# Retention heads: the gated output is turned in 32x32 blocks by VectorE and carried between partitions by SyncE's transfers, instead of being transposed on TensorE

## The chip, the core and the metric

The kernel runs on one core of a Trainium2 chip. The metric is device time in microseconds (us) of one execution. The kernel before takes 1221.31 us (median of 3 runs, 1220.66 to 1221.42).

## What is computed

A trunk of two layers on 256 tokens of width 2048: a retention layer (8 heads, key width 256, value width 512), a sparse-attention layer, and a final norm, all in float32. The change lies in the retention layer. For each head, per token (cut from the reference):

```python
    mu = jnp.mean(o, axis=-1, keepdims=True)
    var = jnp.mean(jnp.square(o - mu), axis=-1, keepdims=True)
    o = (o - mu) * lax.rsqrt(var + EPS)
    ...
    y = jax.nn.silu(gate.astype(jnp.float32)) * o
    return y.astype(h.dtype) @ w_out
```

The product with `w_out` needs y with the 512 columns of a head on the partitions, while y is made with the 256 tokens on the partitions. So each head's y (two tiles of 128 tokens by 512 columns) has to be transposed: eight blocks of 128x128.

## The kernel before

Every engine has its own hand-written program, and semaphores order them. Weights come in chunks of 1 MB (128 partitions, 4 rows of 512 values), numbered n in the order of use. For each chunk:

- SyncE (`sp`, function `chunk`) waits until VectorE has split chunk n-4, and issues two transfers into one of four slots of `w_raw`.
- ScalarE (`high`) rounds the chunk into `w_hi`, as soon as it has landed and TensorE is done with chunk n-4.
- VectorE (`low`) makes `w_lo`, the rest.
- TensorE multiplies: three products for each block, of high and low parts.

A retention head h from 1 on is 16 steps, c = 0 to 15, each one chunk: 0 to 3 give q and k transposed (`chunk_T`, into the four accumulator banks at once), 4 to 7 give v, 8 to 11 the gate, and 12 to 15 multiply the y of head h-1 with `w_out` (`out_chunk`). Head 0 has only twelve chunks and no output steps. So head 1's steps 0 to 3 are chunks 12 to 15, and its step 4 is chunk 16; head 2's step 0 is chunk 28. At step c ScalarE and VectorE prepare the chunk of step c+3 (`ahead`), and then do what else stands at that step. Heads 1 to 6 are a hardware loop.

What surrounds y:

- Step 12 (step 11 in head 0): VectorE subtracts the mean and multiplies with the gate (`head_y`, into `y_sb`, which is the memory of `silu_gate`). ScalarE scales by the deviation and raises `y_ready`.
- Step 0 of the next head: TensorE transposes (`transpose_y`, L1274, into the banks side2 and side3). ScalarE copies them into `yT_hi` (`high_yT`, L593), and VectorE makes `yT_lo` (`low_yT`, L881) and raises `yT_done`.
- Step 3 of the next head: ScalarE (`take_low`, L587) and VectorE (`take_T`, L842) empty the four accumulator banks of q and k, 1 to 4 in that order. TensorE waits for the first of them before it begins step 4, `bank_free(...)`.
- Step 4: TensorE waits for `yT_done` before the scores, which use bank side2.
- Steps 12 to 15: VectorE adds each output step to the residual (`add_residual`, L829); this frees the banks that the next head's step 0 fills.

Each engine works strictly in its program's order, so whatever stands behind a wait is late with it.

Of the kernel before, what the change touches and what calls it, by code (L numbers as in the profile page):

```python
# [25 lines left out]
F32 = mybir.dt.float32  # L26
# [5 lines left out]
P = 128  # L32
EPS = 1e-6
COLS = 512
KPC = 4
# [3 lines left out]
BRANCHES = 3  # L39
CMP_LEN, CMP_STRIDE = 32, 16  # L40
RET_HEADS = 8
NSA_HEADS = 16


def known(n, value):

    return type(n) is int and n == value


def trunk(nc, x, x_cols, columns, ret_w_in, ret_w_out, nsa_w_in, cmp_w1_k, cmp_w2_k,  # L50
# [30 lines left out]
    with ExitStack() as ctx:  # L81
# [3 lines left out]
        def sem(name):  # L85
            return ctx.enter_context(nc.semaphore(name))
# [44 lines left out]
        with ExitStack() as first_layer:  # L131
# [10 lines left out]
            sT_hi = early("sT_hi", [P, 3 * P], F32R)  # L142
            sT_lo = early("sT_lo", [P, 3 * P], F32R)
        y_sb = silu_gate

        with ExitStack() as sparse_part:
            def aside(name, shape, dt=F32):
# [78 lines left out]
        side_read = sem("side_read")  # L226
        y_ready = sem("y_ready")
        yT_psum, yT_hi_done, yT_done = sem("yT_psum"), sem("yT_hi_done"), sem("yT_done")

        rstd_row_psum, rstd_row_ready = sem("rstd_row_psum"), sem("rstd_row_ready")  # L230
        both_made, half_psum, half_ready = sem("both_made"), sem("half_psum"), sem("half_ready")
# [62 lines left out]
        def nsa_uses(g):  # L294
            return tuple(u if known(g, 0) else u + 4 * g - 2 for u in NSA_USES)
# [21 lines left out]
            return SCORES_AFTER[g].get(c - 1) if c else SCORES_AFTER[g - 1].get(11) if g else None  # L317

        FIRST_SCORES = 4 * KV_GROUPS - 3
        NSA_TAIL_USES = tuple(u + 3 for u in nsa_uses(G - 1))  # L320

        def out_projected(g):
# [29 lines left out]
        def _(sp):  # L352
# [19 lines left out]
            def first_inputs():  # L372
# [27 lines left out]
                for n in range(len(PIECES), 12):  # L400
# [7 lines left out]
                            sp.dma_start(res[:, t, :], x_rows[:, t, :]).then_inc(rows_in[t], 16)  # L408
                    chunk(n // RING, s, by_rows(s, ret_in, KPC * j, 2 * D if kind == "v" else 4 * D))

            def ret_inputs(h):
                q = ret_q(h)
                for s in range(RING):
                    chunk(q, s, by_columns(s, ret_in, KPC * s, h * DK, D + h * DK))
                for s in range(RING):
                    chunk(q + 1, s, by_rows(s, ret_in, KPC * s, 2 * D + h * COLS))
                for s in range(RING):
                    chunk(q + 2, s, by_rows(s, ret_in, KPC * s, 4 * D + h * COLS))

# [101 lines left out]
        def _(act):  # L521
# [65 lines left out]
                    act.copy(low_part[m % 3], parts[m][:, S:2 * S]).then_inc(low_copied, 1)  # L587

            def high_yT(h):
                act.wait_ge(yT_psum, h + 1)  # L590
                to = last_head_yT[0] if known(h, H - 1) else yT_hi
                for i in range(2):
                    act.copy(to[:, 2 * i:2 * i + 2, :], side[2 + i][:, :].rearrange("p (a b) -> p a b", a=2)).then_inc(yT_hi_done, 1)  # L593

# [190 lines left out]
        def _(dve):  # L785
# [82 lines left out]
            def head_y(h):  # L868
# [5 lines left out]
                                                   op0=ALU.subtract, op1=ALU.mult)  # L874
                ins.then_inc(side_read, 1)

            def low_yT(h):
                hi, lo = last_head_yT if known(h, H - 1) else (yT_hi, yT_lo)
                for i in range(2):
                    dve.wait_ge(yT_hi_done, 2 * h + i + 1)  # L880
                    ins = dve.tensor_tensor(lo[:, 2 * i:2 * i + 2, :], side[2 + i][:, :].rearrange("p (a b) -> p a b", a=2),  # L881
                                            hi[:, 2 * i:2 * i + 2, :].bitcast(F32), ALU.subtract)
                ins.then_inc(yT_done, 1)

            def retention(h):
                first = known(h, 0)
                q = ret_q(h)
                for c in range(3 if first else 0, 12 if first else RET_C):
                    if first and c == 5:
                        take_T(h, qT[:, 0, :], qT[:, 1, :], kT[:, 0, :], kT[:, 1, :])  # L890
                    ahead(q, c)
                    if first and c == 5:
                        mean_square(0)
                    if c == 3 and not first:
                        take_T(h, qT[:, 0, :], qT[:, 1, :], kT[:, 0, :], kT[:, 1, :])
                    if c == (6 if first else 5):
                        dve.wait_ge(sT_psum, h + 1)
                        dve.wait_ge(first_decay_in if first else decays_in, 16)
                        if first:
                            dve.wait_ge(rstd_done, 1)  # L900
                        mask = decays[:, bass.ds(h, 1), :].rearrange("p a b -> p (a b)")
                        scores = parts[0] if first else side[2]
                        for t, (a, z) in enumerate(((0, 2 * P), (2 * P, 3 * P))):
                            ins = dve.scalar_tensor_tensor(out=sT[:, a:z], in0=scores[:, a:z], scalar=rstd[:, 0, t:t + 1], in1=mask[:, 0:z - a],
                                                           op0=ALU.mult, op1=ALU.mult)
                        ins.then_inc(sT_masked, 1)
                    if c == (7 if first else 6):
                        dve.wait_ge(sT_hi_done, h + 1)
                        dve.tensor_tensor(sT_lo[:, :], sT[:, :], sT_hi[:, :].bitcast(F32), ALU.subtract).then_inc(sT_ready, 1)
                    if c == (8 if first else 7):  # L910
                        v_acc = first_acc["v"] if first else acc[0]
                        for t in range(TT):
                            dve.wait_ge(v_hi_done, TT * h + t + 1)
                            dve.scalar_tensor_tensor(out=v_lo[:, t, :], in0=v_acc[t][:, :], scalar=rstd[:, 0, t:t + 1],
                                                     in1=v_hi[:, t, :].bitcast(F32), op0=ALU.mult, op1=ALU.subtract).then_inc(acc_free[0], 1)
                    if c == (9 if first else 8):
                        head_stats(h)
                    if c >= 12:
                        add_residual(4 * q + c, c % 2, c - 12)
                    if c == (11 if first else 12):  # L920
                        head_y(h)
                    if c == 0 and not first:
                        low_yT(h - 1)
                    if c == 14 and known(h, H - 1):
                        low_yT(h)

# [227 lines left out]
        def _(pe):  # L1154
# [126 lines left out]
            def retention(h):  # L1281
# [3 lines left out]
                for c in range(12):  # L1285
                    if first and c in QK_AT:
                        first_chunk_T(c)
                    elif first and c < len(PIECES):
                        first_chunk(c)
                    elif first:  # L1290
                        j = OPENING[:c].count(OPENING[c])
                        chunk(c // RING, c % RING, hT_hi, hT_lo, KPC * j, first_acc[OPENING[c]], False, j == CG - 1)
                    elif c < 4:
                        chunk_T(q, c, (u, u))
                    else:
                        pair = c // 4 - 1
                        in_chunk(q + c // 4, c, acc[pair], lambda t: bank_free(pair, t, u + 1))
                    if c == 0 and not first:
                        transpose_y(h - 1)
                    if c == (6 if first else 4):  # L1300
                        scores = parts[0] if first else side[2]
                        for pair in range(2):
                            pe.wait_ge(*bank_free(pair, 1, u + 1))
                        if not first:
                            pe.wait_ge(yT_done, h)
                        else:
                            pe.wait_ge(hT_done, CG)
                        for i in range(2):
                            pe.matmul(scores[:, 0:2 * P], kT[:, i, 0:P], qT[:, i, :], start=(i == 0), stop=(i == 1))  # L1309
                        for i in range(2):  # L1310
                            ins = pe.matmul(scores[:, 2 * P:3 * P], kT[:, i, P:2 * P], qT[:, i, P:2 * P], start=(i == 0), stop=(i == 1))
                        ins.then_inc(sT_psum, 1)
                    if c == (9 if first else 8):
                        pe.wait_ge(sT_ready, h + 1)
                        pe.wait_ge(*bank_free(0, 1, u + 2))
                        if not first:
                            pe.wait_ge(side_read, h)
                        for t, tiles in enumerate((((0, 0),), ((P, 0), (2 * P, 1)))):
                            for n, (at, keys) in enumerate(tiles):
                                w = slice(at, at + P)  # L1320
                                pe.matmul(side[t][:, :], sT_hi[:, w], v_hi[:, keys, :], start=(n == 0), stop=False)
                                pe.matmul(side[t][:, :], sT_hi[:, w], v_lo[:, keys, :], start=False, stop=False)
                                ins = pe.matmul(side[t][:, :], sT_lo[:, w], v_hi[:, keys, :], start=False, stop=(n == t))
                        ins.then_inc(o_psum, 1)
# [232 lines left out]
```

## Time and profile before

| | before |
|---|---|
| median of 3 runs | 1221.31 us |
| the profiled execution's own time | 1220.75 us |
| its span, first to last instruction | 1218.9 us |
| TensorE busy | 1210.9 us, 99% of the span |
| VectorE busy | 741.1 us, 61% |
| ScalarE busy | 559.5 us, 46% |
| GpSimd busy | 46.4 us, 4% |
| transfers | 223.82 MB, 184 GB/s on the mean |
| granted TensorE clock, mean | 0.999 of full speed |

An engine is busy while it executes; waits and the issue of transfers aren't counted. In a row of the timeline the first number is the start in us from the span's start, the second the time until the end of the last instruction of the row; "idle before" is the engine's own idle time ahead of it and what ended it. PE is TensorE's matmul, PEld its weight load, ACT is ScalarE, DVE is VectorE, SPq is SyncE's issue of transfers.

### The profile page before, as it was taken

The numbers are of one execution on the slowest core, as the hardware profiler recorded it, in microseconds if no ns is written. First come the engines' busy times: TensorE is split into PE (matmuls) and PEld (weight loads), VectorE is DVE, ScalarE is ACT, GpSimd is POOL, SyncE is SP. The second block draws the span as 40 slices with busy tenths as digits, with TensorE's granted clock in tenths as the row PEclk, the third lists the DMA queues.
The fourth block names the chain that finished last, engine by engine and source line by source line (L and its number), as shares of the span: only waits on it lengthen the run. The fifth ranks groups of instructions, "written<-read, shape, count | busy, mean of one in ns | idle before, by whom it ended". The sixth has DMA issues, their size and how long they took to land.

```text
span 1218.9 us, 16067 instructions
## 1 busy us (share of the span) xinstructions
PE 1210.9 (99%) x6186; PEld 1027.8 (84%) x6186; DVE 741.1 (61%) x907; ACT 559.5 (46%) x726; POOL 46.4 (4%) x55
## 2 busy tenths in 40 slices
PE   9999999999999999999999999999999999999997
PEld 8888888888888888888888888888888888888886
DVE  6654564465465465464464467565456688787886
ACT  6743343343343343343344346433354467374554
POOL 0100000000000000000000010000000000000000
PEclk9999999999999999999999999999999999999999
DMA  9965555555555555555555575655543454454532
GB/s 310 376 216 179 173 194 185 172 188 191 172 182 195 173 177 199 175 174 199 177 173 194 185 237 195 218 185 185 182 164 104 138 174 158 158 168 139 172 105 103
DMA packets 130158, 223.82 MB, mean 184 GB/s; under 512 B 7248, under 2 KB 40544, under 8 KB 129728
## 3 DMA queue, kind: packets, MB, share of 16 engines
q1 hardware_dynamic: 128096, 215.90, 53.2%
q0 software_dynamic: 1728, 7.10, 1.7%
q8 instruction: 31, 0.51, 0.2%
q10 hardware_dynamic: 288, 0.18, 0.0%
q14 instruction: 15, 0.12, 0.0%
HBM read 221.06 MB, written 2.10 MB: 183 GB/s over the span
## 4 chain that ended last, share of the span: by engine, by line
PE 98%; issue 1%; DVE 0%; ACT 0%; POOLq 0%; POOL 0%; DVEq 0%
PE acc L1199 23%; PE acc L1173 15%; PE acc L1175 15%; PE acc L1174 15%; PE acc L1200 12%; PE side L1173 2%; PE side L1175 2%; PE side L1174 2%; PE side L1364 2%; PE acc L1230 1%; PE side L1435 1%; PE side L1389 1%; PE side L1274 1%; PE acc L1234 1%; PE side L1309 0%
## 5 line engine op out<-in xcount | busy, mean ns | idle before, releaser
L789 DVE TENSOR_TENSOR w_lo<-w_raw,w_hi 128x2048 fp32r<-128x2048 f32 x153 | 350.4, 2290 | 316.3 <-ACT w_hi L527 315.2
L527 ACT CAST w_hi<-w_raw 128x2048 fp32r<-128x2048 f32 x153 | 291.8, 1911 | 312.6 <-PE acc L1175 202.4
L1199 PE MATMUL acc<-hT,w_hi 128*128 128x512 f32 x1216 | 431.0, 399 | 0.0
L1200 PE MATMUL acc<-hT,w_lo 128*128 128x256 f32 x1216 | 339.8, 279 | 0.0
L1199 PEld LDWEIGHTS acc<-hT,w_hi 128*128 128x128 f32 x1216 | 228.2, 188 | 53.7 <-issue 0.6
L1200 PEld LDWEIGHTS acc<-hT,w_lo 128*128 128x128 f32 x1216 | 229.3, 189 | 0.7
L1173 PE MATMUL acc<-w_hi,hT 128*128 128x512 f32 x480 | 187.6, 391 | 0.0
L1175 PE MATMUL acc<-w_hi,hT 128*128 128x512 f32 x480 | 187.0, 389 | 0.0
L1174 PE MATMUL acc<-w_lo,hT 128*128 128x512 f32 x480 | 186.8, 389 | 0.0
L1173 PE MATMUL acc<-w_hi,yT_hi 128*128 128x512 f32 x320 | 125.7, 393 | 0.0
L1175 PE MATMUL acc<-w_hi,yT_lo 128*128 128x512 f32 x320 | 124.6, 389 | 0.0
L1174 PE MATMUL acc<-w_lo,yT_hi 128*128 128x512 f32 x320 | 124.6, 389 | 0.0
L1175 PEld LDWEIGHTS acc<-w_hi,hT 128*128 128x128 f32 x480 | 90.1, 188 | 18.9
L1173 PEld LDWEIGHTS acc<-w_hi,hT 128*128 128x128 f32 x480 | 90.1, 188 | 18.5
L1174 PEld LDWEIGHTS acc<-w_lo,hT 128*128 128x128 f32 x480 | 90.2, 188 | 18.2
L1066 DVE TENSOR_TENSOR w_lo<-w_raw,w_hi 128x2048 fp32r<-128x2048 f32 x39 | 89.5, 2294 | 2.5 <-ACT w_hi L722 2.3
L722 ACT CAST w_hi<-w_raw 128x2048 fp32r<-128x2048 f32 x39 | 74.8, 1919 | 29.9 <-PE acc L1175 25.5
L1173 PEld LDWEIGHTS acc<-w_hi,yT_hi 128*128 128x128 f32 x320 | 60.1, 188 | 13.0 <-issue 0.7
L1175 PEld LDWEIGHTS acc<-w_hi,yT_lo 128*128 128x128 f32 x320 | 60.1, 188 | 12.7
L1174 PEld LDWEIGHTS acc<-w_lo,yT_hi 128*128 128x128 f32 x320 | 60.1, 188 | 12.1
L829 DVE TENSOR_TENSOR res<-acc,res 128x512 f32<-128x512 f32 x88 | 56.6, 684 | 17.0 <-PE acc L1175 16.6
L587 ACT COPY stage<-acc 128x256 f32<-128x256 f32 x80 | 29.5, 371 | 53.4 <-PE acc L1200 51.6
(218 smaller groups left out, 1089.8 us busy)
## 6 DMA issues: line engine op xcount, KB each, us to landing
w_raw<-in_ret_w_in SPq DMA_DIRECT2D x180, 512.0 KB, 4.3
w_raw<-in_nsa_w_in SPq DMA_DIRECT2D x112, 512.0 KB, 4.3
w_raw<-in_ret_w_out SPq DMA_DIRECT2D x64, 512.0 KB, 4.5
w_raw<-in_nsa_w_out SPq DMA_DIRECT2D x32, 512.0 KB, 4.6
w_raw<-in_ret_w_in SPq DMA_DIRECT2D x23, 256.0 KB, 4.6
res<-in_x SPq DMA_DIRECT2D x2, 1024.0 KB, 11.4
arena<-in_nsa_cmp_w_k POOLq DMA_DIRECT2D x1, 2048.0 KB, 11.4
arena<-in_nsa_cmp_w_v POOLq DMA_DIRECT2D x1, 2048.0 KB, 10.4
```

Source lines behind the costliest of these rows:

```text
L527: act.copy(w_hi[:, s, :, :], w_raw[:, s, :, :]).then_inc(hi_done, 1)
L587: act.copy(low_part[m % 3], parts[m][:, S:2 * S]).then_inc(low_copied, 1)
L722: act.copy(w_hi[:, part_slot(g, c + 2), :, :], w_raw[:, s, :, :]).then_inc(hi_done, 1)
L789: dve.tensor_tensor(w_lo[:, s, :, :], w_raw[:, s, :, :], w_hi[:, s, :, :].bitcast(F32), ALU.subtract).then_inc(lo_done, 1)
L829: dve.tensor_tensor(at, acc[pair][t][:, :], at, ALU.add).then_inc(acc_free[pair], 1)
L1066: dve.tensor_tensor(w_lo[:, slot, :, :], w_raw[:, s, :, :], w_hi[:, slot, :, :].bitcast(F32), ALU.subtract).then_inc(lo_done, 1)
L1173: pe.matmul(o, xT_hi[:, k0 + i, tok], w_hi[:, slot, i, :], start=a, stop=False)
L1174: pe.matmul(o, xT_hi[:, k0 + i, tok], w_lo[:, slot, i, :], start=False, stop=False)
L1175: ins = pe.matmul(o, xT_lo[:, k0 + i, tok], w_hi[:, slot, i, :], start=False, stop=z)
L1199: pe.matmul(parts[m][:, :], w_hi[:, slot, i, w], hT[:, k, :, :], start=(k == 0), stop=False)
L1200: ins = pe.matmul(parts[m][:, 0:S], w_lo[:, slot, i, w], hT[:, k, 0, :], start=False, stop=(k == KT - 1))
L1364: ins = pe.matmul(side[2 + b][:, a - extra:z], qhT[:, r, t * P:(t + 1) * P], keys[:, 0:z - a + extra], start=True, stop=True)
```

## The change

The y of heads 0 to 6 no longer goes through TensorE. VectorE transposes all 32x32 blocks of y at once, each within its own 32 partitions, into `y_turned` (the memory of `kwT`, which the first layer doesn't use). SyncE then moves blocks between the four groups of 32 partitions by 16 transfers of 32 partitions x 256 values (32 KB each), back into the memory of `y_sb`. ScalarE and VectorE read the moved y there instead of in the banks of TensorE. The y of head 7 is transposed on TensorE as before.

```diff
+            def move_y(h):
+                sp.wait_ge(y_turned_done, h + 1)
+                n = YTILES * Q
+                for a in range(QUADS):
+                    for k in range(QUADS):
+                        sp.dma_start(y_moved[Q * k:Q * k + Q, a * n:(a + 1) * n],
+                                     y_turned[Q * a:Q * a + Q, k * n:(k + 1) * n]).then_inc(y_blocks_moved, 16)
...
                 for s in range(RING):
                     chunk(q + 1, s, by_rows(s, ret_in, KPC * s, 2 * D + h * COLS))
+                    if s == 0:
+                        move_y(h - 1)
...
             def high_yT(h):
-                act.wait_ge(yT_psum, h + 1)
-                to = last_head_yT[0] if known(h, H - 1) else yT_hi
+                if not known(h, H - 1):
+                    act.wait_ge(y_blocks_moved, 16 * QUADS * QUADS * (h + 1))
+                    for t in range(TT):
+                        act.copy(yT_tile(yT_hi, t), y_tile(t)).then_inc(yT_hi_done, 1)
+                    return
...
+            def turn_y(h):
+                dve.wait_ge(y_ready, h + 1)
+                dve.transpose(y_turned, y_sb[:, :, :].rearrange("p t (f k c) -> p k (t f) c", f=KPC, k=QUADS)).then_inc(y_turned_done, 1)
...
             def low_yT(h):
-                hi, lo = last_head_yT if known(h, H - 1) else (yT_hi, yT_lo)
+                if not known(h, H - 1):
+                    for t in range(TT):
+                        dve.wait_ge(yT_hi_done, TT * h + t + 1)
+                        ins = dve.tensor_tensor(yT_tile(yT_lo, t), y_tile(t), yT_tile(yT_hi, t).bitcast(F32), ALU.subtract)
+                    ins.then_inc(yT_done, 1)
+                    return
...
                     if c == 0 and not first:
                         low_yT(h - 1)
+                    if c == (11 if first else 13) and not known(h, H - 1):
+                        turn_y(h)
...
                         in_chunk(q + c // 4, c, acc[pair], lambda t: bank_free(pair, t, u + 1))
-                    if c == 0 and not first:
-                        transpose_y(h - 1)
```

How this stands in the engines' programs, first on SyncE, in the loop over the heads. The rows are the issues for the last chunk of a head's q and k (4x256) and for its first two of v (2x512); `silu_gate<-kwT` are the new transfers. Before:

```order
L356 ISA
L358 ISA
L358 DMA w_raw<-in_ret_w_in 128x2x512
L358 ISA
L358 DMA w_raw<-in_ret_w_in 128x2x512
L356 REGISTER_ALU
L358 ISA
L358 DMA w_raw<-in_ret_w_in 128x2x512
```

And of the change:

```order
L370 ISA
L372 ISA
L372 DMA w_raw<-in_ret_w_in 128x2x512
L372 ISA
L372 DMA w_raw<-in_ret_w_in 128x2x512
L431 DMA silu_gate<-kwT 32x256 x16
L370 REGISTER_ALU
L372 ISA
L372 DMA w_raw<-in_ret_w_in 128x2x512
```

The sixteen transfers stand behind the head's fifth chunk (chunk 16 in head 1, chunk 32 in head 2) and ahead of its sixth.

On VectorE, in the loop, the steps 12 to 14 of a head. Before:

```order
L829 TENSOR_TENSOR res<-acc,res 128x512 x2
L870 REGISTER_ALU
L873 SCALAR_TENSOR_TENSOR silu_gate<-side,mv,silu_gate 128x512 x2
L788 ISA
L789 TENSOR_TENSOR w_lo<-w_raw,w_hi 128x2048
L826 REGISTER_ALU
L829 TENSOR_TENSOR res<-acc,res 128x512 x2
L788 REGISTER_ALU
L789 TENSOR_TENSOR w_lo<-w_raw,w_hi 128x2048
L826 REGISTER_ALU
L829 TENSOR_TENSOR res<-acc,res 128x512 x2
```

And of the change:

```order
L859 TENSOR_TENSOR res<-acc,res 128x512 x2
L900 REGISTER_ALU
L903 SCALAR_TENSOR_TENSOR silu_gate<-side,mv,silu_gate 128x512 x2
L818 ISA
L819 TENSOR_TENSOR w_lo<-w_raw,w_hi 128x2048
L856 REGISTER_ALU
L859 TENSOR_TENSOR res<-acc,res 128x512 x2
L910 STREAM_TRANSPOSE kwT<-silu_gate 128x1024
L818 REGISTER_ALU
L819 TENSOR_TENSOR w_lo<-w_raw,w_hi 128x2048
L856 REGISTER_ALU
L859 TENSOR_TENSOR res<-acc,res 128x512 x2
```

The one new instruction stands behind the residual add of step 13; the split of the next chunk comes after it. In head 0, which has no such steps, it stands right behind `head_y`, the last instruction of the head.

## Rows read from the trace of the kernel before

**Rows 1.** The page: the chain that ended last, by engine.
```profile
PE 98%; issue 1%; DVE 0%; ACT 0%; POOLq 0%; POOL 0%; DVEq 0%
```

**Rows 2.** Waits of TensorE (waited for: us in total, times, longest).
```profile
PE side L1279 <- DVE stage L851: 1.1, 1, 1.1
```

**Rows 3.** Timeline of TensorE, end of head 1's step 0.
```profile
80.53 0.40 PE L1199 MATMUL acc<-hT,w_hi 128*128 128x512 f32 x1
...
80.89 0.40 PE L1199 MATMUL acc<-hT,w_hi 128*128 128x512 f32 x1
...
81.25 1.03 PE L1274 MATMUL side<-ident,silu_gate 128*128 128x128 f32 x8
...
82.46 0.40 PE L1199 MATMUL acc<-hT,w_hi 128*128 128x512 f32 x1
```

**Rows 4.** Line L1274: count, duration ns min/median/max, first and last start.
```profile
L1274 PE MATMUL side<-ident,silu_gate x64: 270/272/273, 81.2 to 714.0; 128*128 128x128 f32 x64
```

**Rows 5.** Timeline of VectorE, head 1's end, steps 14 and 15.
```profile
160.55 2.29 DVE L789 TENSOR_TENSOR w_lo<-w_raw,w_hi 128x2048 fp32r<-128x2048 f32 x1
162.75 1.28 DVE L829 TENSOR_TENSOR res<-acc,res 128x512 f32<-128x512 f32 x2
...
167.65 1.29 DVE L829 TENSOR_TENSOR res<-acc,res 128x512 f32<-128x512 f32 x2 [1.20 <-PE acc L1175]
```

**Rows 6.** Timeline of TensorE, first matmul of head 2's step 0.
```profile
167.45 0.39 PE L1199 MATMUL acc<-hT,w_hi 128*128 128x512 f32 x1
```

**Rows 7.** Timeline of ScalarE, head 2's step 0: the copies of y.
```profile
174.17 1.07 ACT L593 CAST yT_hi<-side 128x512 fp32r<-128x512 f32 x2 [4.60 <-PE side L1274]
```

**Rows 8.** Groups of instructions by shape (busy us, mean ns): VectorE from SBUF, 128 and 1024 values.
```profile
L984 DVE TENSOR_SCALAR arena<-arena,factor 128x128 f32<-128x128 f32 x64 | 16.1, 316 | 0.0
...
L849 DVE SCALAR_TENSOR_TENSOR arena<-arena,stage 128x1024 f32<-128x1024 f32 x10 | 12.2, 1220 | 0.3
```

**Rows 9.** Groups of instructions: ScalarE's casts of y from SBUF.
```profile
L734 ACT CAST yT_hi<-arena 128x512 fp32r<-128x512 f32 x6 | 3.5, 620 | 6.5 <-PE acc L1175 4.0 <-DVE arena L1073 2.5
```

**Rows 10.** Timeline of SyncE in the opening, without a loop's address arithmetic.
```profile
3.65 0.91 SPq L396 DMA_DIRECT2D w_raw<-in_ret_w_in  x2
4.61 0.91 SPq L388 DMA_DIRECT2D w_raw<-in_ret_w_in  x2
```

**Rows 11.** Line L358: issue of a chunk's transfers, ns min/median/max, and landing.
```profile
L358 SPq DMA_DIRECT2D w_raw<-in_ret_w_in x180: 368/373/1933, 25.5 to 655.4; - x180
...
DMA to landing us min/median/max: 3.4/4.3/13.7
```

**Rows 12.** The output's six transfers, us from issue to landing.
```profile
DMA to landing us min/median/max: 2.1/2.6/3.7
```

**Rows 13.** Timeline of ScalarE, head 0's end to head 1's step 3.
```profile
78.55 1.34 ACT L627 ACTIVATE silu_gate<-silu_gate,head_rstd 128x512 f32<-128x512 f32 x2 [1.48 <-DVE silu_gate L873]
...
82.32 1.08 ACT L593 CAST yT_hi<-side 128x512 fp32r<-128x512 f32 x2 [0.63 <-PE side L1274]
...
95.23 0.36 ACT L587 COPY stage<-acc 128x256 f32<-128x256 f32 x1
```

**Rows 14.** Timeline of VectorE, splits of chunks 14 and 18, then q.
```profile
72.36 2.29 DVE L789 TENSOR_TENSOR w_lo<-w_raw,w_hi 128x2048 fp32r<-128x2048 f32 x1 [3.62 <-ACT w_hi L527]
...
95.36 2.29 DVE L789 TENSOR_TENSOR w_lo<-w_raw,w_hi 128x2048 fp32r<-128x2048 f32 x1 [3.25 <-ACT w_hi L527]
97.57 0.75 DVE L842 TENSOR_TENSOR qT<-acc,stage 128x256 f32<-128x256 f32 x2
```

**Rows 15.** Timeline of SyncE: the issue of chunk 18.
```profile
74.81 0.93 SPq L358 DMA_DIRECT2D w_raw<-in_ret_w_in  x2
```

**Rows 16.** Timeline of TensorE, first matmul of head 1's step 4.
```profile
98.76 0.39 PE L1173 MATMUL acc<-w_hi,hT 128*128 128x512 f32 x1
```

**Rows 17.** Stretches: PE, PEld, DVE, ACT, POOL busy, granted clock, DMA share, GB/s.
```profile
20.00:30.00 10.00, 10.00 (x54) 8.55 (x53) 8.22 (x14) 7.79 (x14) 1.27 (x2) 1.00 1.05 359
...
1210.00:1218.00 8.00, 1.99 (x17) 1.78 (x15) 4.08 (x11) 2.35 (x7) 0.56 (x1) 0.85 0.35 130
```

More of the change, by code:

```diff
@@ L41 @@
 RET_HEADS = 8
+QUADS = 4
+Q = P // QUADS
 NSA_HEADS = 16
@@ L144, in trunk @@
         y_sb = silu_gate
+        YTILES = TT * KPC
+        y_turned = kwT[:, :, :].rearrange("p g s -> p (g s)")
+        y_moved = y_sb[:, :, :].rearrange("p t n -> p (t n)")
         with ExitStack() as sparse_part:
@@ L228, in trunk @@
         yT_psum, yT_hi_done, yT_done = sem("yT_psum"), sem("yT_hi_done"), sem("yT_done")
+        y_turned_done, y_blocks_moved = sem("y_turned_done"), sem("y_blocks_moved")
         rstd_row_psum, rstd_row_ready = sem("rstd_row_psum"), sem("rstd_row_ready")
@@ L319, in trunk, with y_tile, yT_tile @@
         FIRST_SCORES = 4 * KV_GROUPS - 3
+        def y_tile(t):
+            return y_moved.rearrange("p (a n c) -> p a n c", a=QUADS, c=Q)[:, :, t * KPC:(t + 1) * KPC, :].rearrange("p a f c -> p f a c")
+        def yT_tile(yT, t):
+            return yT[:, :, t * P:(t + 1) * P].rearrange("p f (a c) -> p f a c", a=QUADS)
         NSA_TAIL_USES = tuple(u + 3 for u in nsa_uses(G - 1))
@@ L589, in high_yT @@
             def high_yT(h):
-                act.wait_ge(yT_psum, h + 1)
-                to = last_head_yT[0] if known(h, H - 1) else yT_hi
+                if not known(h, H - 1):
[3 more added lines that the diff above has]
+                    return
+                act.wait_ge(yT_psum, 1)
+                to = last_head_yT[0]
                 for i in range(2):
@@ L875, in head_y @@
                 ins.then_inc(side_read, 1)
+            def turn_y(h):
+                dve.wait_ge(y_ready, h + 1)
+                dve.transpose(y_turned, y_sb[:, :, :].rearrange("p t (f k c) -> p k (t f) c", f=KPC, k=QUADS)).then_inc(y_turned_done, 1)
             def low_yT(h):
-                hi, lo = last_head_yT if known(h, H - 1) else (yT_hi, yT_lo)
+                if not known(h, H - 1):
[4 more added lines that the diff above has]
+                    return
+                hi, lo = last_head_yT
                 for i in range(2):
```

## The prediction

> **What bounds the kernel now.** I read first the chain that ended last: TensorE holds 98% of it [rows 1], so the kernel is as long as TensorE's program and its waits. Then the waits of TensorE: it waited once for anybody, 1.1 us at the very start [rows 2]. Two things follow. Whatever is taken from TensorE's program is gained in full, as long as it still waits for nobody. And VectorE, ScalarE and SyncE have cover now, so work added to them is free until one of them makes TensorE wait. The questions are what the transposes take, and whether the new way of y is always ahead of TensorE.
>
> **What is removed.** In the timeline of TensorE, two matmuls of the same kind begin 0.36 us apart (80.53, 80.89). With eight transposes between them, the next pair begins at 82.46, 1.21 us after the first transpose at 81.25, where it would have begun 0.35 us after it [rows 3]. So a group costs 0.86 us. (Its bar of 1.03 us overlaps its neighbours.) There are 64 transposes, eight groups, all alike to 3 ns [rows 4]. Seven groups go: 7 x 0.86 = 6.0 us.
>
> **What is added, in the looped heads.** VectorE gets one instruction over 128x1024 values behind step 13's add. The trace has no such operation; the nearest are 316 ns for 128 values and 1220 ns for 1024 values with two inputs [rows 8]: I take 1.2 us. From below, nothing suggests less than half of that, 0.6. From above I take 2.3, the time of a split, which has twice the values per partition [rows 14]. At head 1's end VectorE is done with step 13's add at 160.6 [rows 5], and y has long been ready. Y is turned at 161.8. SyncE begins about 0.15 us later: the split that began at 72.36 and took 2.29 released the issue at 74.81 [rows 14, 15]. Sixteen issues follow. In the opening, without address arithmetic, two of them begin 0.96 us before the next two, 0.48 apart [rows 10]; in the loop the issue itself takes 0.37 [rows 11]. I take 0.45, near the higher one, since only that one is of issues that stand back to back. The last then begins at 162.0 + 15 x 0.45 = 168.7 and lands 2.1 later, the least that any transfer out of SBUF took [rows 12]: 170.8. ScalarE began its copies of y at 174.17 [rows 7]. So y comes earlier than before, and would up to 0.67 us for each issue. Chunk 33 is issued some 6 us later than it was; it is used five steps of some 5.5 us after step 0, and its cast stands two steps behind, so that is covered too.
>
> What is late on VectorE in a looped head: the split of step 14, its add, the split of step 15, and the add that frees the third bank, 160.6 + T + 2.2 + 1.3 + 2.2 + 0.7 = 167.0 + T [rows 5]. TensorE enters that bank half through step 0, 167.45 + 2.8 = 170.3 (a step of 32 matmuls, in pairs of 0.35, is 5.6 us) [rows 3, 6]. The cover holds up to T = 3.3 us; with 1.2 it costs nothing.
>
> The copies now read SBUF: 620 ns for a half of y [rows 9] against half of 1.07 [rows 7]. That is under 0.2 us per head and is covered likewise, as is VectorE's subtraction from SBUF, which has as many values as before.
>
> **What is added in head 0.** Here y is turned as the head's last act and is wanted at once, as head 0 has no output steps. Step by step:
> - Y is ready at 78.55 + 1.34 = 79.9 [rows 13]; turned at 81.1; SyncE begins at 81.25.
> - The last of 16 issues begins at 81.25 + 6.75 = 88.0, and lands at 90.1.
> - ScalarE waits for it, where it began the copies at 82.32 before [rows 13]. Two copies of 0.6: 91.3. Behind them stands the cast of chunk 16 (1.9): 93.2.
> - VectorE splits chunks 16, 17 and 18 at 2.2 us each [rows 5]: 99.8 at the best.
> - But SyncE has been held since chunk 16. Chunk 18, issued at 74.81 before [rows 15], now follows chunk 17, whose second half is issued at 89.0 and lands 4.3 later [rows 11], at 93.3. Another megabyte at 359 GB/s [rows 17] takes 2.9 us: 96.2. Its cast ends at 98.1, its split at 100.3.
> - Behind that stand the copies that empty the banks of q and k, done from 95.23 on before, and VectorE's add, from 97.57 on [rows 13, 14]. The first bank is free at 100.3 + 0.4 = 100.7.
> - TensorE wants it at the beginning of head 1's step 4: 98.76 [rows 16] less the 0.86 saved, 97.9. It waits 2.8 us.
>
> After that the order is restored: each step of TensorE is 5.5 us, a cast and a split together 4.1, and the preparation runs three steps ahead.
>
> **The sum.** 6.0 - 2.8 = 3.2 us less. The profiled execution took 1220.75 us, 1.85 more than its span, and 0.56 less than the median. It would become 1217.5, and the median 1221.31 - 3.2 = 1218.1 us.
>
> The bounds of the wait: with 0.37 per issue and 1.05 to land, y alone would let TensorE through at 97.9, and chunk 18, 1.2 us earlier, would hold it 1.6; if that chunk lands as fast as the quickest (3.4, [rows 11]), 1.0 or less. With 0.56 per issue (0.93 for a pair, less one of 0.37, [rows 15, 11]) and 2.6 to land, it waits 4.5; with 0.7 more on the turning, 5.2. The gain is thus 0.8 to 5.0.
>
> **Against a rule of the Trainium skill.** For the turning I read 1.2 us from rows 8. The page "VectorE: DVE Perf Modes", section on the three transpose paths, has 311 ns for a 128x128 tile of 2-byte values on VectorE, and 390 ns on TensorE. Eight tiles at 311 ns would be 2.5 us (an estimate from that page), and the sum by it 6.0 - 2.8 - 1.3 = 1.9 us gained. But 311 ns is about what the trace has for any operation over 128 values (316), most of it a fixed cost that one instruction pays once. So I stay with 1.2; no run here shows it yet.
>
> **The rivals.**
> *A, the forecast:* head 1 waits once, the looped heads never. 1218.1 us, own range 1216.3 to 1220.5.
> *B, all hidden:* issues of 32 partitions go much faster than those of 128 rows, some 0.15 us each, and all lands by 86; then nothing is late. For it: each moves 32 KB, an eighth of the smallest issues timed there at 0.48. Against it: the loop's 512 KB issues take 0.37, and the opening's with far less data no less. 1221.3 - 6.0 = 1215.3. The Trainium skill speaks for it: "DMA: Bandwidth & Descriptors", section on issuing engines, calls the sequencer's time to start a transfer usually small beside the transfer.
> *C, the wait in head 1 takes the gain:* slow issues (0.56), the turning at 2.3 us, and a lower clock after the stop. In the last 8 us, with TensorE busy for 1.99 of them, the granted clock is 0.85 on the mean, so part of it at the lower of the two levels, 1.2 instead of 2.4 GHz [rows 17]. A stretch as long as the wait, 3 us, at half speed would lose 1.5. Waits 5.6 + 1.5 against 6.0: 1222.4, or 1220.9 without the clock.
> *D, slower:* the turning is above 3.3 us. Then each of the six looped heads waits at step 0's third bank for T - 3.3, and head 1 for 2.8 + T - 1.2. Against 6.0 this breaks even at 7T = 24.2, T = 3.5. At 4.4 us (four times the slope of rows 8, if a 4-byte value passed in pieces): 2.8 + 3.2 + 6.6 - 6.0 = 6.6 us slower, 1227.9. Against it: every row of VectorE over 4-byte values has about 1 ns per value. The Trainium skill ("Vector Engine (DVE) Microarchitecture Reference", section 3.8) has one element per cycle and lane for it.
>
> **The numbers.** A 0.60, B 0.15, C 0.15, D 0.10. The likeliest gives 1218.1. The range 1215.2 to 1221.8 reaches to B and over C without the clock, and leaves out D and the ends, under 2 in 10. No change is what lies within 0.2% (2.4 us), about what a measurement of this kernel can tell: 1218.9 to 1223.7. Of A two thirds lie below, 0.40, and B adds 0.15: faster 0.55. The rest of A and nearly all of C: same 0.34. Slower 0.11.
>
> **What would show it.** Right: TensorE has waits of 2 to 4 us at head 1's step 4 for VectorE's q, and none in the heads after it; 8 transposes are left; VectorE's new instruction takes 1.2 us; SyncE's 16 issues stand 0.45 apart, the first at 81.3, and the copies of y begin at 90.1 in head 1 and near 171 in head 2, less the shift. It would be wrong by an issue under 0.3 us (B), by a turning above 2.3 us (C, then D), by waits of TensorE at step 0 of the looped heads, or by a granted clock under 1.00 near 100 us.

## The result and the profile after

The change is slower: 1224.83 us (median of 9 runs, 1224.55 to 1225.90) against 1221.23 us (9 runs, 1220.44 to 1222.32) of the kernel before in the same rounds. The ratio is 1.0033, 95% interval 1.0023 to 1.0043. Forecast were 1218.1 us and a range of 1215.2 to 1221.8. The profiled execution took 1225.6 us with a span of 1223.7, 4.8 us longer than before in both.

TensorE now waits for VectorE once, in head 1, where before it waited for nobody but at the start [rows 2]. The waits of TensorE after the change (waited for: us in total, times, longest):

```profile
PE acc L1216 <- DVE qT L872: 6.6, 1, 6.6
PE side L1322 <- DVE stage L881: 1.1, 1, 1.1
```

The place is the one that was forecast, step 4 of head 1, whose first matmul began at 98.76 before [rows 16]. The timeline of TensorE there: the last matmul of step 3, the stop, and the first matmuls of step 4 at their full and then at their usual pace.

```profile
97.63 0.28 PE L1243 MATMUL acc<-hT,w_lo 128*128 128x256 f32 x1
104.46 0.80 PE L1216 MATMUL acc<-w_hi,hT 128*128 128x512 f32 x1 [6.55 <-DVE qT L872]
105.06 0.63 PE L1217 MATMUL acc<-w_lo,hT 128*128 128x512 f32 x1
105.48 0.63 PE L1218 MATMUL acc<-w_hi,hT 128*128 128x512 f32 x1
...
108.47 0.41 PE L1216 MATMUL acc<-w_hi,hT 128*128 128x512 f32 x1
108.72 0.39 PE L1217 MATMUL acc<-w_lo,hT 128*128 128x512 f32 x1
```

Behind the stop the matmuls stand 0.43 us apart, and from 108.47 on 0.23 to 0.25, as in the kernel before. The stretches (length, PE busy, granted clock, DMA share, GB/s) say why:

```profile
98.00:104.00 6.00, 0.00 (x0) 0.80 1.04 389
104.00:105.00 1.00, 0.54 (x1) 0.50 1.05 389
105.00:106.00 1.00, 1.00 (x4) 0.50 1.04 379
...
108.00:109.00 1.00, 1.00 (x5) 0.76 0.96 360
109.00:110.00 1.00, 1.00 (x6) 1.00 0.21 80
```

The granted clock (1.00 is the upper of the two levels, 2.4 GHz) fell during the stop to its lower level, 1.2 GHz, and came back 4 us after TensorE had resumed. The nine matmuls from 104.46 to 108.47 took 4.0 us where nine take 2.05 at 0.228: 2.0 us lost on top of the wait.

What led to the stop, first on SyncE: its transfers of y (start, until the end of the last), and, from the page of that line, duration of an issue and time to landing (min/median/max):

```profile
80.73 10.10 SPq L431 DMA_DIRECT2D silu_gate<-kwT  x16
91.11 18.92 SPq L372 DMA_DIRECT2D w_raw<-in_ret_w_in  x14
```

```profile
L431 SPq DMA_DIRECT2D silu_gate<-kwT x112: 523/591/605, 80.7 to 635.4; - x112
...
DMA to landing us min/median/max: 1.8/1.8/2.9
```

Sixteen issues took 10.10 us. The last began at 80.73 + 10.10 - 0.59 = 90.24, so they stand 0.63 us apart, not 0.45. The same stretch on ScalarE, which answers to [rows 13]:

```profile
79.33 1.90 ACT L552 CAST w_hi<-w_raw 128x2048 fp32r<-128x2048 f32 x1
92.10 1.14 ACT L618 CAST yT_hi<-silu_gate 128x512 fp32r<-128x512 f32 x2 [10.87 <-DMA silu_gate<-kwT]
93.15 1.91 ACT L552 CAST w_hi<-w_raw 128x2048 fp32r<-128x2048 f32 x1
97.25 1.90 ACT L552 CAST w_hi<-w_raw 128x2048 fp32r<-128x2048 f32 x1 [2.19 <-DMA w_raw<-in_ret_w_in]
99.85 1.90 ACT L552 CAST w_hi<-w_raw 128x2048 fp32r<-128x2048 f32 x1 [0.69 <-DMA w_raw<-in_ret_w_in]
101.65 0.92 ACT L612 COPY stage<-acc 128x256 f32<-128x256 f32 x3
```

The copies of y start at 92.1 and not at 82.3. Then the casts of chunks 17 and 18 wait for their landing, at 97.25 and 99.85, and only behind them stand the copies that empty the banks. VectorE ends the chain (it answers to [rows 14]); its first row is the turning of y:

```profile
79.46 1.25 DVE L910 STREAM_TRANSPOSE kwT<-silu_gate 128x1024 f32<-128x1024 f32 x1 [1.40 <-ACT silu_gate L657]
...
101.78 2.29 DVE L819 TENSOR_TENSOR w_lo<-w_raw,w_hi 128x2048 fp32r<-128x2048 f32 x1 [0.30 <-ACT w_hi L552]
103.99 0.75 DVE L872 TENSOR_TENSOR qT<-acc,stage 128x256 f32<-128x256 f32 x2
```

Then the looped heads. The time from one head to the next is read from ScalarE's scaling of y, heads 2 and 3 of before and of the change:

```profile
245.85 1.34 ACT L627 ACTIVATE silu_gate<-silu_gate,head_rstd 128x512 f32<-128x512 f32 x2 [5.02 <-DVE silu_gate L873]
...
337.70 1.34 ACT L627 ACTIVATE silu_gate<-silu_gate,head_rstd 128x512 f32<-128x512 f32 x2 [5.02 <-DVE silu_gate L873]
```

```profile
252.97 1.34 ACT L657 ACTIVATE silu_gate<-silu_gate,head_rstd 128x512 f32<-128x512 f32 x2 [5.01 <-DVE silu_gate L903]
...
344.26 1.34 ACT L657 ACTIVATE silu_gate<-silu_gate,head_rstd 128x512 f32<-128x512 f32 x2 [5.02 <-DVE silu_gate L903]
```

A head takes 91.29 us where it took 91.85, and so do all six (91.29 or 91.30 each). That is 0.57 us less, not 0.86, with no wait. The difference lies in the four steps of q and k. In head 2 of before, the sixteen pairs ahead of the transposes take 5.65 us (167.45 [rows 6] to 173.10), 0.353 each; the last 47 pairs behind them take 16.30, 0.3468 each:

```profile
173.10 1.03 PE L1274 MATMUL side<-ident,silu_gate 128*128 128x128 f32 x8
...
174.32 0.40 PE L1199 MATMUL acc<-hT,w_hi 128*128 128x512 f32 x1
...
190.62 0.39 PE L1173 MATMUL acc<-w_hi,hT 128*128 128x512 f32 x1
```

In the change the same 47 pairs take 16.61 us, 0.3534 each:

```profile
181.15 0.40 PE L1242 MATMUL acc<-hT,w_hi 128*128 128x512 f32 x1
...
197.76 0.40 PE L1216 MATMUL acc<-w_hi,hT 128*128 128x512 f32 x1
```

Head 1 went from 75.42 (78.55 to 153.97) to 83.59 (78.09 to 161.68). The books close: seven times 0.57 is 4.0 us less, 6.6 of stop and 2.0 of low clock are 8.6 more, together 4.6 of the 4.8 us of the span.

### The profile page after: what moved, and what is told of

The parts are those of the page before. It is cut to its first block, busy times and chain, and to the rows that moved or that the text cites. A ratio compares the mean times of both kernels' runs of the same rounds, so it can differ in the third digit from the quotient of the medians.

```text
span 1223.7 us, 16080 instructions
## 1 busy us (share of the span) xinstructions
PE 1209.2 (99%) x6130; PEld 1023.5 (84%) x6130; DVE 748.6 (61%) x914; ACT 559.6 (46%) x726; POOL 46.4 (4%) x55
## 4 chain that ended last, share of the span: by engine, by line
PE 96%; issue 1%; SPq 1%; DMA 1%; DVE 0%; ACT 0%; POOLq 0%; POOL 0%; DVEq 0%; ACTq 0%
PE acc L1242 22%; PE acc L1216 15%; PE acc L1217 15%; PE acc L1218 15%; PE acc L1243 11%; PE side L1216 2%; PE side L1218 2%; PE side L1217 2%; PE side L1405 2%; PE acc L1273 1%; PE side L1476 1%; SPq L431 1%; PE side L1430 1%; PE acc L1277 1%; DMA w_raw<-in_ret_w_in 1%
```

## The experiments

Below, M stands for the theory that the traces gave: one event in head 1, brought by SyncE's issues, makes the loss, and every other head gains. Experiments 2 to 4 build on the first, the fifth on the kernel before, the others on the change. The name in brackets is the one that the expectations use. Where a kernel ran once, its time is that one run's; the change's own profiled run (1225.6) and its median (1224.83) show what one run is worth, and verdicts rest on waits and periods.

**1. Head 0's y back on TensorE** (head0_on_tensore). Head 1 is written out ahead of the loops, so that it alone can differ:

```diff
-            with pe.Fori(1, H - 1) as h:
+            retention(1)
+            with pe.Fori(2, H - 1) as h:
...
+                    if c == 0 and known(h, 1):
+                        transpose_y(0)
```

> The change, but head 0's y is transposed on TensorE as before (head 1 is written out instead of being the loop's first pass); heads 1 to 6 are turned and moved. Theory M (the loss is one event: in head 1 the sixteen issues of 0.64 us on SyncE make TensorE stop for 6.6 us and then run at half speed for 4 us; each other head gains 0.57 us): no wait of TensorE at head 1's step 4, granted clock 1.00 throughout, periods of the looped heads 91.3 us as in the change, time 1221.2 - 6 x 0.57 = 1217.8 us. Rival R (the turning and the transfers slow TensorE everywhere a little, and the stop is only part): periods stay, but the time is at 1219.5 us or above, since the loss outside head 1 stays.

Measured: 1217.89 us (11 runs), ratio to before 0.9979, interval 0.9970 to 0.9988. No wait in the retention heads. (One of 0.6 us in the opening, on a cast, is in some of the traces and not in others, and is none of the change's.) Periods 91.29 and 91.30 as in the change, head 1 75.43 as before. M holds: what the change loses lies in head 1, and the other six heads alone make it faster than before, by 6 x 0.57 = 3.4 forecast and 2.5 measured (interval 1.5 to 3.7).

**2. The same with one transpose left** (plus_one_transpose).

```diff
                     if c == 0 and known(h, 1):
                         transpose_y(0)
+                    elif c == 0 and not first:
+                        pe.transpose(side[3][:, 0:P], ident[:, :], ident[:, :])
```

> As head0_on_tensore, with one transpose of 128x128 (of the identity, into a bank that nobody reads) left on TensorE behind step 0 of heads 2 to 7. Theory M2 (a step of q and k takes TensorE 5.65 us while the steps before had no transposes, and 5.55 us behind them: the eight transposes gave back 0.3 us in steps 1 to 3 by changing TensorE's pace): steps 1 to 3 return to 5.55 us, period 91.3 - 0.3 + 0.1 = 91.1 us, time 1.0 to 1.5 us below head0_on_tensore. Rival R2 (the 0.3 us per head are lost to the transfers or to VectorE's turning in the same memory): the period grows by 0.1 to 91.4 us, and the time by 0.6 us.

Measured: 1216.55 us (6 runs), ratio 0.9968, interval 0.9956 to 0.9980; 1.3 us below the kernel without it, on the same chip; its six times (1216.27 to 1217.16) and the other's eleven (1217.15 to 1218.28) just touch. The period is 91.09 or 91.10. So a kernel with one useless transpose more per head is faster, as M2 has it and R2 does not. The timeline of TensorE shows it in head 2, from the second pair behind the transpose to the first matmul of step 4:

```profile
263.94 0.27 PE L1348 MATMUL side<-ident 128*128 128x128 f32 x1
...
264.40 0.40 PE L1246 MATMUL acc<-hT,w_hi 128*128 128x512 f32 x1
...
280.69 0.39 PE L1220 MATMUL acc<-w_hi,hT 128*128 128x512 f32 x1
```

264.40 to 280.69 are 16.29 us for 47 pairs, 0.3466 us each. The transpose costs 0.46 - 0.35 = 0.11.

**3. An ordinary matmul in its place** (plus_one_matmul).

```diff
-                        pe.transpose(side[3][:, 0:P], ident[:, :], ident[:, :])
+                        pe.matmul(side[3][:, 0:P], hT_hi[:, 1, 0:P], hT_hi[:, 0, 0:P], start=True, stop=True)
```

> As plus_one_transpose, with an ordinary matmul of 128x128 in place of the transpose. Theory M2a (any instruction out of the steps' pattern resets the pace): period 91.1 us, as with the transpose. Rival M2b (it is the transpose as such): pace 5.65 us, period 91.3 + 0.1 = 91.4 us.

Measured: period 91.38 or 91.39, one run of 1217.9 us. The same stretch:

```profile
263.87 0.22 PE L1348 MATMUL side<-hT 128*128 128x128 f32 x1
...
264.33 0.39 PE L1246 MATMUL acc<-hT,w_hi 128*128 128x512 f32 x1
...
280.94 0.40 PE L1220 MATMUL acc<-w_hi,hT 128*128 128x512 f32 x1
```

16.61 us for the same 47 pairs, 0.3534 each. The matmul costs the same 0.11 and gives nothing back: M2b. So it is not the interruption but something about the transpose: being one, or its 4-byte operands (the matmul's were rounded ones). These two weren't told apart.

**4. The one transpose ahead of step 0** (one_transpose_first).

> As plus_one_transpose, but the one transpose stands ahead of step 0 of heads 2 to 7 and not behind it. Theory M2 (a transpose sets TensorE's pace for the steps of q and k behind it until other matmuls follow): all four steps run at 5.55 us, and the period is 91.1 - 0.1 = 91.0 us. Rival (it is the interruption between step 0 and 1 that counts): the pace stays at 5.65 us and the period is 91.3 + 0.1 = 91.4 us.

Measured: periods 91.00, 91.46, 91.00, 91.45 in turn, one run of 1218.0 us. Neither expectation holds as it was put. In one head all steps of q and k ran at the quick pace (5.55 us), in the next none did (5.65). So a transpose ahead of the steps doesn't always bring the quick pace, and what else decides it stays open.

**5. SyncE held, y from TensorE** (hold_syncE_only). The kernel before, with the turning and the transfers added, into memory that nobody reads:

```diff
                     chunk(q + 1, s, by_rows(s, ret_in, KPC * s, 2 * D + h * COLS))
+                    if s == 0:
+                        move_y(h - 1)
```

> The kernel before with all transposes of y on TensorE, plus VectorE's turning and SyncE's sixteen transfers at their places in the change, into memory that nobody reads. So y comes in time, and only SyncE is held. Theory H (chunks 17 and 18 behind the sixteen issues make TensorE stop, not y itself): a wait of 5.5 to 6.6 us at head 1's step 4, low clock after it, about 8 us longer than before, 1229. Rival Y (the late y holds ScalarE and VectorE, and the chunks are in time): no wait, time as before within 1 us.

Measured: one run of 1229.89 us, against a median of 1220.42 of before in those rounds. Head 1 takes 84.21 us, 8.79 more: 7.1 of wait and 1.7 of low clock. TensorE's wait, and ScalarE beside it:

```profile
PE acc L1200 <- DVE qT L860: 7.1, 1, 7.1
```

```profile
81.97 1.08 ACT L611 CAST yT_hi<-side 128x512 fp32r<-128x512 f32 x2 [0.63 <-PE side L1301]
82.93 1.93 ACT L545 CAST w_hi<-w_raw 128x2048 fp32r<-128x2048 f32 x1
98.02 1.90 ACT L545 CAST w_hi<-w_raw 128x2048 fp32r<-128x2048 f32 x1 [13.16 <-DMA w_raw<-in_ret_w_in]
101.10 1.90 ACT L545 CAST w_hi<-w_raw 128x2048 fp32r<-128x2048 f32 x1 [1.18 <-DMA w_raw<-in_ret_w_in]
```

Y comes in time (81.97), and yet chunks 17 and 18 come late and TensorE stops for 7.1 us (5.5 to 6.6 were expected, 6.6 is the change's). Theory H: holding SyncE is enough by itself. The later periods are 91.85 to 91.88, those of before: neither VectorE's turning nor the transfers cost a looped head anything.

**6. Y late, SyncE's chunks in time** (moves_behind_chunk18). In the change, `move_y` behind the third chunk of v:

```diff
-                    if s == 0:
+                    if s == 2:
                         move_y(h - 1)
```

> The change with SyncE's sixteen transfers two chunks later in its program, behind chunk 18 (in head 1) instead of behind chunk 16. Chunks 17 and 18 then land long before they are needed, and y lands as late as in the change, at 92.1. So this is the late y alone, as hold_syncE_only was the held SyncE alone. By the rows of the change: copies until 93.2, casts of chunks 16 to 18 until 98.9, splits until 101.7, first bank free at 102.1, against 97.6 wanted: a wait of 4.5 us, the clock falls as with twelve transfers, time 1222 to 1223 us. Rival (the late y costs nothing by itself): no wait, 1217.8. In the looped heads y lands at about 188 against a limit near 188.5; if the wait shows there too, the time is above 1224.

Measured: one run of 1224.66 us.

```profile
PE acc L1216 <- DVE qT L872: 5.1, 2, 4.2
```

The wait of head 1 is 4.2 us (4.5 expected), and a second one of 0.9 appears in head 7, whose period is 92.37. In head 1 the clock fell again, which added 1.9 us. The time is thus above the 1222 to 1223 expected. Here ScalarE's casts of chunks 16 to 18 wait for no landing, and VectorE's three splits stand in a row from 95.66, behind the y that came at 92.68 (a row of ScalarE and one of VectorE):

```profile
92.68 1.14 ACT L618 CAST yT_hi<-silu_gate 128x512 fp32r<-128x512 f32 x2 [10.86 <-DMA silu_gate<-kwT]
95.66 6.70 DVE L819 TENSOR_TENSOR w_lo<-w_raw,w_hi 128x2048 fp32r<-128x2048 f32 x3 [1.03 <-ACT w_hi L552]
```

So the late y alone costs 4.2 as well. The two ways stand side by side, and the chunks' is the longer by 2 to 3 us. The step by step sum had the same order, but closer together (100.7 against 100.2).

**7 and 8. Fewer transfers** (twelve_moves, eight_moves). The change with twelve of the sixteen, or with eight (the range is then 2); a quarter or a half of y is left unmoved:

```diff
-                for a in range(QUADS):
+                for a in range(3):
```

> The change with 12 of the 16 transfers per head; a quarter of y is left unmoved (that part of the computation is wrong). The wait at head 1's step 4 should be 6.6 - 4 x 0.64 = 4.0 us. Theory K (the fall of the granted clock belongs to the length of the stop: 6.6 us brought it, 1.3 us did not): if 4.0 us is long enough, the granted clock falls to 0.50 behind it and the head costs 1.5 to 2 us more, time 1222; if not, 1220. Rival: the clock falls whenever TensorE stops and the transfers keep on, whatever the length, which the eight transfers with 1.3 us already speak against.

> The change with 8 of the 16 transfers per head; the other half of y is left unmoved (that part of the computation is wrong). Eight issues less are 8 x 0.64 = 5.1 us. Theory M: the wait at head 1's step 4 falls from 6.6 to 1.5 us, the clock stays at 1.00, and the time is 1224.8 - 5.1 - 2.0 = 1217.7 us. Rival (the wait comes from the time to land or from VectorE's turning, not from the number of issues): the wait stays above 4 us and the time above 1221 us.

Measured: twelve, a wait of 4.7 us (4.0 expected) and one run of 1222.78; eight, a wait of 1.3 us (1.5 expected) and one run of 1218.29. The wait goes 6.6, 4.7, 1.3 with 16, 12, 8 issues. It follows the start of chunk 18's cast, 99.85, 97.86 and 94.40 (6.6, 4.7 and 1.3 us of wait). The start moves by 2.0 and 3.5 us for four issues less each time, 2.7 on the mean, where four times 0.63 are 2.5. By the chain of each trace, the second transfer of chunk 18 started at 93.48, 90.19 and 87.62 and was on its way for 6.3, 7.6 and 6.7 us; why the landing takes longer with twelve isn't shown. The granted clock in the stretches of twelve and of eight:

```profile
102.00:103.00 1.00, 0.53 (x2) 1.00 1.03 381
103.00:104.00 1.00, 1.00 (x4) 0.51 1.12 301
...
106.00:107.00 1.00, 1.00 (x5) 0.78 0.71 272
```

```profile
95.00:100.00 5.00, 3.72 (x20) 1.00 1.05 391
```

A stop of 4.7 us brought the clock to 0.50 for a little over 3 us, though only after TensorE had resumed; one of 1.3 did not move it. So whether the second cost comes depends on the length of the stop: the rival, that every stop brings it, fails. Its size doesn't follow that length, as experiment 11 shows.

**9. Half of the transfers issued by ScalarE** (half_from_scalare). Ahead of its cast at step 0:

```diff
+                    if c == 0 and not first:
+                        act.wait_ge(y_turned_done, h)
+                        n = YTILES * Q
+                        for a in range(QUADS // 2, QUADS):
+                            for k in range(QUADS):
+                                act.dma_start(y_moved[Q * k:Q * k + Q, a * n:(a + 1) * n],
+                                              y_turned[Q * a:Q * a + Q, k * n:(k + 1) * n]).then_inc(y_blocks_moved, 16)
```

> The whole change, with 8 of the 16 transfers issued by SyncE and 8 by ScalarE, which issues them ahead of its cast at step 0. Theory M (what counts is the issue time of one queue, 0.64 us each): the two series run side by side, SyncE is free after 5.1 us, the wait at head 1's step 4 falls to about 1.3 us as with eight transfers, the clock stays, and the time is 1218 to 1219 us. Rival S (the 0.64 us is a limit that both queues share): the issues stretch to 1.2 us each on both, all are out no earlier than 91 us, and the wait stays above 5 us, time 1224.

Measured: 1218.65 us (10 runs), ratio 0.9987, interval 0.9977 to 0.9997, a wait of 1.4 us. The two series:

```profile
81.15 5.05 SPq L431 DMA_DIRECT2D silu_gate<-kwT  x8
```

```profile
81.16 5.38 ACTq L637 DMA_DIRECT2D silu_gate<-kwT  x8
```

SyncE's eight take what its eight took alone in experiment 8 (5.04), and ScalarE's are out at 86.5 and not after 91: the 0.64 us belong to the issuing engine, not to something both share. Here both ways are shortened at once: SyncE is free earlier, and y lands earlier. M holds, and all of the change's work is done here, only not by one engine in a row.

**10. A quarter of the bytes** (narrow_moves).

> The change with each of the sixteen transfers cut to 64 of its 256 values (8 KB instead of 32 KB; three quarters of y are left unmoved, that part of the computation is wrong). Theory P1 (the 0.64 us of an issue are a fixed cost of the instruction): issues 0.64 us apart as before, wait 6.6 us, time 1224.8. Rival P2 (the issue follows the bytes or the queue's drain): issues below 0.5 us apart, wait below 4.5 us, time below 1222.

Measured: issues of 523/590/606 ns, a wait of 6.3 us, one run of 1224.92. P1: a quarter of the bytes makes the issue no shorter.

**11. Over 128 partitions** (moves_over_128_partitions).

> The change with sixteen transfers of the same 32 KB each, but as 128 partitions x 64 values with source and target in the same partition, instead of 32 partitions x 256 values (nothing is moved between partitions; that part of the computation is wrong). Theory Q (32 partitions, or source and target in different ones, make the issue longer than the 0.48 us of the opening): issues 0.48 us apart, wait 6.6 - 15 x 0.16 = 4.2 us. Rival Q2 (an SBUF source, or any transfer in the loop that stands back to back, takes 0.64): no change, time 1224.8.

Measured: issues of 481/601/611 ns, a wait of 7.1 us, one run of 1226.49. Q2: neither the 32 partitions nor the crossing of partitions makes the issue long. Q2 names two causes, an SBUF source or the place, and two rows speak against either by itself. The kernel before writes its output from SBUF to HBM, four transfers back to back in 1.81 us, issues of 345 to 470 ns:

```profile
L452 SPq DMA_DIRECT2D out<-w_raw x6: 345/440/470, 1204.2 to 1215.8; - x6
1214.43 1.81 SPq L452 DMA_DIRECT2D out<-w_raw  x4
```

And in the change, the first weight transfer right behind the sixteen takes SyncE 0.38 us:

```profile
91.11 0.38 SPq L372 DMA_DIRECT2D w_raw<-in_ret_w_in  x1
```

What is left is that source and target both lie in SBUF, which no run varied.

Head 1 is 2.2 us longer than in experiment 10, 0.8 of it by the wait. The rest is the granted clock, which came back only at about 110.9, 5.9 us after TensorE had resumed:

```profile
110.00:111.00 1.00, 1.00 (x4) 0.54 0.54 109
```

Head 1 took 85.00 us; less 74.85 (75.42 - 0.57) and the wait, the low clock cost 3.0. Experiment 5 had the same wait of 7.1 us and lost 1.7. So a stop's length doesn't give the size of this cost; the 2.0 of the change is one value out of 1.7 to 3.0.

## Why the prediction was wrong

**The removal, 7 x 0.86 = 6.0: wrong, 4.0.** The gap of 0.86 us between neighbours was measured rightly. But it was taken for the whole effect. Behind the eight transposes, TensorE's pairs of q and k run at 0.347 us, without them at 0.353. I had looked at one pair ahead of the group, 0.36 [rows 3], and taken the 0.35 of others for rounding. Over 48 pairs it is 0.3 us a head. Experiment 2 shows that one transpose behind step 0 is enough to bring it, experiment 3 that an ordinary matmul there is not, and experiment 4 that a transpose ahead of step 0 does it in every other head only. What TensorE does differently is not seen in any row.

**The issue, 0.45 us: wrong, 0.63 to 0.64, and outside its bracket of 0.37 to 0.56.** This is the largest miss in the wait, and it made the stop long enough for the clock to fall. By itself it would not have turned the sign: with 5.7 us of wait (below) against 6.0 the sum still has 0.3 to gain. Between the forecast of 3.2 less and the 4.6 more of the measured terms lie 7.8 us: 3.8 of wait, 2.0 of removal and 2.0 of clock. The prices came from transfers out of HBM, in the opening and in pairs in the loop [rows 10, 11]; none of them was from SBUF to SBUF. Fifteen times 0.18 are 2.7 us. The bracket was drawn from rows of another kind and had no margin for that. (Two readings around it were wrong as well. Rival B calls 32 KB an eighth of the smallest issues timed; the first two in rows 10 carry 128 KB each, so it is a quarter. And the bounds add 0.7 us for the turning where its own bracket, 1.2 to 2.3, gives 1.1; rival C has it right with 5.6 us of wait.) The Trainium skill ("DMA: Bandwidth & Descriptors", section on issuing engines) calls the sequencer's time usually small beside the transfer. For a transfer of 32 KB the trace says otherwise: 0.59 us of issue against 1.8 from issue to landing. The issues stand in a row, 0.63 apart.

**The landing, 2.1: close, 1.8.** The turning, 1.2 us: right, 1.235. The estimate of 2.5 us from the Trainium skill's 311 ns per tile ("VectorE: DVE Perf Modes") is not borne out: one instruction over all eight tiles, of 4-byte values, costs half of that.

**The place and the chain: right.** Head 1's step 4, by VectorE's q, behind the landings of chunks 17 and 18, and no wait in the looped heads. With the measured 10.1 us of issue in place of 7.2, the same sum gives 2.8 + 2.9 = 5.7. The rest of the 6.6 lies in the landings: chunk 17 landed 5.6 us after the issue of its second half (91.11 + 0.56 to 97.25), not 4.3, and chunk 18 2.6 behind it, not 2.9.

**The clock: a part of a rival, and it came.** It was priced at 1.5 us in rival C, and cost 2.0; the forecast itself, with a wait of 2.8, had it at nothing. No run here has a stop between 1.4 and 4.2 us, so whether 2.8 would have been short enough isn't shown. C's form was near the truth (waits 5.6 + 1.5 against 6.0 gave 1222.4), but I gave it 0.15, and held that it needed a slow turning. It needed only slow issues, and its nearness is in part luck: its 5.6 us of wait stand on a turning of 2.3 us that did not come, and its 6.0 on a removal that gave 4.0. With the measured terms, -4.0 + 6.6 + 2.0 = 4.6 us more. That is the profiled pair's difference within 0.2; the medians differ by 3.6, within an interval of 2.8 to 5.3.

## What to carry to other kernels

Where one engine bounds a kernel and waits for nobody, taking work from it pays only if every way that replaces it is ahead at its worst place. Here six heads waited nowhere, and the one hand-over with no output steps to cover it decided. Count the issues of small transfers as time of the engine that issues them, with all that is queued behind them, and split them over two issuing engines or leave the tight place on the old way: the version of experiment 2, 1216.55 us against 1220.42 of the kernel before beside it, is the fastest of all. And compare the pace of the instructions around a removed group, not only the gap that it leaves.

## What the runs showed of the hardware

- A transfer from SBUF to SBUF costs SyncE 0.59 to 0.60 us, and 0.63 to 0.64 to the next, for 32 KB and for 8 KB, over 32 or 128 partitions; ScalarE issued eight in 5.38. Transfers of weights from HBM stood 0.48 apart in the opening, and the issues of the output, from SBUF to HBM, took 0.44.
- VectorE turned 128x1024 values of 4 bytes in 32x32 blocks in 1.235 us.
- With stops of TensorE of 4.2 to 7.1 us (six traces) the granted clock fell to 0.50, and came back 2.9 to 5.9 us after TensorE had resumed, at a cost of 1.7 to 3.0 us; with stops of 1.3 and 1.4 us it stayed at 1.00. The Trainium skill ("TensorE: Matmul & The Clock Gate", Part 1) has the lower level as the default that activity releases, and the traces agree so far: the clock came back only behind the restart, in all six.
- Pairs of matmuls (512 and 256 columns) ran at 0.353 us, and at 0.347 behind the transposes of step 0, or behind one there; an ordinary matmul in its place changed nothing, and one transpose ahead of step 0 brought 0.347 in every other head.
